# Picking the first eight experts of a head from an 8 by 8 grid of key sums

**Profiler page.** The page is one execution under the profiler, slowest core; times in us unless marked ns, Lnnn a source line. Parts: engine busy times, 40 slices in busy tenths (PEclk is TensorE's granted clock), DMA queues, the critical chain, the costliest instruction groups (busy, mean ns, idle before and its releaser), DMA issues.

```text
span 300.9 us, 3890 instructions; the slowest of 8 cores (293.7 to 300.9 us)
## 1 busy us (share of the span) xinstructions
PE 187.5 (62%) x1616; PEld 100.3 (33%) x1616; DVE 116.1 (39%) x270; ACT 42.2 (14%) x111; POOL 39.1 (13%) x43
## 2 busy tenths in 40 slices
PE   0699699569999987576788669500724242333324
PEld 0388588253475453211574217200100000000001
DVE  0810785407024031100310106898753545444453
ACT  2300310301026120111001102102100000000003
POOL 1000010000000000000000000574642433400000
PEclk9999899956999999955879656955555555555555
DMA  6979999999999999999999999499999999999990
GB/s 135 310 207 288 318 331 341 340 343 334 345 320 335 340 329 331 323 334 338 351 343 338 331 346 332 149 332 319 317 319 343 338 343 345 331 347 344 341 349 23
DMA packets 14621, 94.21 MB, mean 313 GB/s; under 512 B 2239, under 2 KB 2824, under 8 KB 3596
## 3 DMA queue, kind: packets, MB, share of 16 engines
q1 hardware_dynamic: 9852, 60.41, 60.7%
q0 software_dynamic: 4752, 33.56, 33.0%
HBM read 93.76 MB, written 0.20 MB: 312 GB/s over the span
## 4 chain that ended last, share of the span: by engine, by line
DMA 59%; PE 24%; DVE 6%; SPq 5%; issue 3%; ACT 1%; POOL 1%; DVEq 0%
DMA ring<-in_weights 31%; DMA ring<-in_experts,arena 24%; PE bank L319 19%; DMA onehot_sb<-in_onehot 2%; SPq L245 2%; DMA past_rows<-rows 2%; PE bank L569 1%; DVE arena L939 1%; DVE arena L875 1%; POOL ring L287 1%; SPq L262 1%; PE bank L423 1%; SPq L260 1%; PE bank L512 1%; DVE arena L872 1%
## 5 line engine op out<-in xcount | busy, mean ns | idle before, releaser
L319 PE MATMUL bank<-ring,arena 128*32 128x256 f32 (+3 forms) x704 | 69.2, 417 | 12.6 <-DMA ring<-in_weights 8.2
L569 PE MATMUL bank<-ring,arena 128*32 128x256 f32 x256 | 34.4, 634 | 66.8 <-DVE arena L931 66.7
L287 POOL DMA_INDIRECT ring<-in_experts,arena x33 | 36.6, 1109 | 180.4 <-DVE arena L914 146.7
L939 DVE SCALAR_TENSOR_TENSOR arena<-ring,arena 128x1024 f32<-128x1024 f32 x32 | 39.2, 1224 | 41.2 <-DMA ring<-in_experts,arena 41.0
L319 PEld LDWEIGHTS bank<-ring,arena 128*32 128x32 f32 (+1 forms) x704 | 32.6, 126 | 45.0 <-issue 24.3
L569 PEld LDWEIGHTS bank<-ring,arena 128*32 128x32 f32 x256 | 6.7, 142 | 94.0 <-DVE arena L931 93.8
L319 PE MATMUL bank<-arena,ring 128*128 128x256 f32 x128 | 32.4, 421 | 3.1 <-DMA ring<-in_weights 3.1
L319 PEld LDWEIGHTS bank<-arena,ring 128*128 128x128 f32 x128 | 27.2, 214 | 8.1 <-issue 3.6
L319 PE MATMUL bank<-ring,xg 128*32 128x256 f32 x192 | 16.8, 488 | 9.2 <-DMA ring<-in_weights 9.1
L711 ACT ACTIVATE arena<-arena 128x1 f32<-128x1 f32 x32 | 6.5, 203 | 79.8 <-DVE arena L939 79.8
L319 PEld LDWEIGHTS bank<-ring,xg 128*32 128x32 f32 x192 | 6.2, 130 | 18.0 <-DMA ring<-in_weights 11.8
(11 more groups left out here) (170 smaller groups left out, 151.4 us busy)
## 6 DMA issues: line engine op xcount, KB each, us to landing
ring<-in_weights SPq DMA_DIRECT2D x54, 1024.0 KB, 32.3
x_sb<-in_xT SPq DMA_DIRECT2D x2, 512.0 KB, 7.3
mem_sb<-in_mem SPq DMA_DIRECT2D x1, 1024.0 KB, 29.2
ring<-in_subkeys SPq DMA_DIRECT2D x2, 512.0 KB, 31.8
ring<-in_experts,arena POOLq DMA_INDIRECT x33, 32.9
arena<-past_rows SPq DMA_DIRECT2D x4, 56.0 KB, 6.7
out<-arena SPq DMA_DIRECT2D x1, 128.0 KB, 1.7
pack<-in_packed SPq DMA_DIRECT2D x1, 93.5 KB, 7.4
```

The lines of the kernel that those rows point to most:

```text
L287: pool.indirect_dma_start(dst, None, table, bass.IndirectOffsetOnAxis(ap=index.bitcast(u32), axis=0)).then_inc(here, 16)
L319: return nc.tensor.matmul(o, lhsT, rhs, start=start, stop=stop)
L569: last = nc.tensor.matmul(y[j * OWN:(j + 1) * OWN, 0:T].rearrange("p (b c) -> p b c", c=P), l["cd"][:, n % 4, :], v[:, j], start=False, st ...
L939: STT(out=l["junk"], in0=ring[:, slot(n), 0:D], scalar=1.0, in1=l["H"], op0=ALU.mult, op1=ALU.mult, accum_out=l["dots"][:, n:n + 1]).then_ ...
```

**Starting point.**

| | before |
|---|---|
| time, median of three runs | 300.67 us |
| the profiled execution: its span (core 2, the slowest), beside the measured 300.67 us | 300.9 us |
| spans of the eight cores | 293.7 to 300.9 us |
| busy: TensorE, VectorE, ScalarE, GpSimd | 62%, 39%, 14%, 13% |
| gathers on the chain of waits; weights on it | 24%; 31% of the span |
| core 2, 210 to 290 us: DMA share, rate | 1.00, 336 GB/s |
| core 7, 192 to 194 us: DMA share, rate | 1.01, 422 GB/s |
| one gather, GpSimd: busy, 33 of them | 1109 ns, 36.6 us |
| VectorE's first wait for a gather (core 2) | from 216.09 to 217.89 us |

**Task.**

```python
def peer(h, w_query, sub_keys, expert_u, expert_v):
    ...
        qh = (xc @ w_query).reshape(tc, PEER_HEADS, 2, PEER_HALF)
        sc = jnp.einsum('thcd,hcnd->thcn', qh, sub_keys).astype(jnp.float32)
        s_top, i_top = lax.top_k(sc, PEER_TOPK)
        cand = (s_top[..., 0, :, None] + s_top[..., 1, None, :]).reshape(tc, PEER_HEADS, PEER_TOPK * PEER_TOPK)
        cand_idx = (i_top[..., 0, :, None] * PEER_NKEYS + i_top[..., 1, None, :]).reshape(tc, PEER_HEADS, PEER_TOPK * PEER_TOPK)
        s_fin, pos = lax.top_k(cand, PEER_TOPK)
        e_idx = jnp.take_along_axis(cand_idx, pos, axis=-1)
        w = jax.nn.softmax(s_fin, axis=-1)
        u = expert_u[e_idx]
        act = jax.nn.gelu(jnp.einsum('td,thkd->thk', xc, u).astype(jnp.float32))
        coef = (w * act).astype(xc.dtype)
        return jnp.einsum('thk,thkd->td', coef, expert_v[e_idx])
```

**Modification.** For the first eight experts of a head, only the first eight keys of both lists are looked for, and the 64 sums of these are formed and searched. The replacement of those eight keys, the search for the second eight, and the 256 sums follow in the second half. The comparison with `key_no`, the product and the sum over it are 8 wide instead of 16 in the first half. `cand8`, 64 numbers wide, is new.

```diff
--- before.py
+++ after.py
@@ -160,7 +160,7 @@
                   ("sA", T), ("sB", T)]
         later = [("q", T), ("qT", KD, OWN), ("qk", D), ("qkT", KD, P), ("C", T), ("CT", TT, X_H * OWN), ("G", KD, X_H, OWN), ("o", T),
                  ("oT", KD, OWN), ("pq", T), ("qh", KD, OWN), ("H", D), ("sc2", 2, NKEY), ("sv", 2, PK),
-                 ("si", 2, PK), ("sif", 2, PK), ("cand", PK * PK), ("cand2", PK * PK),
+                 ("si", 2, PK), ("sif", 2, PK), ("cand8", 64), ("cand", PK * PK), ("cand2", PK * PK),
                  ("fv", STAGES, PK), ("pos", 8), ("ab", 2, 8), ("abf", 2, 8), ("eq", 2, 8, PK),
                  ("IJ", 2, 8), ("ef", 8), ("eidx", NSEL), ("last_f", 2), ("last_idx", 2), ("w", NSEL), ("wm", 2, STAGES), ("dots", NSEL),
                  ("act", NSEL), ("cd", 4, OWN), ("junk", D), ("ln", T), ("y", T)]
@@ -883,28 +883,33 @@
 
                 def si(a, b):
                     return lambda r: l["si"][:, r, a:b].bitcast(u32)
-                link(top8(both, lambda r: sc[:, r, :], lambda r: l["sv"][:, r, 0:8], si(0, 8)))
-                for r in both:
-                    last = nc.vector.match_replace(l["sc2"][:, r, :], l["sv"][:, r, 0:8], sc[:, r, :], LOWEST)
-                last.then_inc(S(f"sc{s}_read"), 1)
-                dve.wait_ge(S(f"sc{s}_read"), 1)
-                link(top8(both, lambda r: l["sc2"][:, r, :], lambda r: l["sv"][:, r, 8:PK], si(8, PK)))
-                nc.vector.tensor_copy(flat(l["sif"]), flat(l["si"]).bitcast(u32))
-                link(TTn(l["cand"].rearrange("p (a b) -> p a b", a=PK), over(l["sv"][:, 0, :], PK), across(l["sv"][:, 1, :], PK), ALU.add))
                 fv = l["fv"][:, s, :]
-                for half, src in enumerate((l["cand"], l["cand2"])):
+                for half, src in enumerate((l["cand8"], l["cand2"])):
                     k = slice(8 * half, 8 * half + 8)
-                    if half:
+                    grid = 8 * (half + 1)
+                    if half == 0:
+                        link(top8(both, lambda r: sc[:, r, :], lambda r: l["sv"][:, r, 0:8], si(0, 8)))
+                        nc.vector.tensor_copy(l["sif"][:, :, 0:8], l["si"][:, :, 0:8].bitcast(u32))
+                        link(TTn(src.rearrange("p (a b) -> p a b", a=8), over(l["sv"][:, 0, 0:8], 8), across(l["sv"][:, 1, 0:8], 8), ALU.add))
+                    else:
+                        for r in both:
+                            last = nc.vector.match_replace(l["sc2"][:, r, :], l["sv"][:, r, 0:8], sc[:, r, :], LOWEST)
+                        last.then_inc(S(f"sc{s}_read"), 1)
+                        dve.wait_ge(S(f"sc{s}_read"), 1)
+                        link(top8(both, lambda r: l["sc2"][:, r, :], lambda r: l["sv"][:, r, 8:PK], si(8, PK)))
+                        nc.vector.tensor_copy(flat(l["sif"]), flat(l["si"]).bitcast(u32))
+                        link(TTn(l["cand"].rearrange("p (a b) -> p a b", a=PK), over(l["sv"][:, 0, :], PK), across(l["sv"][:, 1, :], PK), ALU.add))
                         link(nc.vector.match_replace(src, fv[:, 0:8], l["cand"], LOWEST))
                     link(top8([0], lambda r: src, lambda r: fv[:, k], lambda r: l["pos"].bitcast(u32)))
 
-                    TS(l["ab"][:, 0, :].bitcast(u32), l["pos"].bitcast(u32), PK.bit_length() - 1, None, ALU.logical_shift_right)
-                    link(TS(l["ab"][:, 1, :].bitcast(u32), l["pos"].bitcast(u32), PK - 1, None, ALU.bitwise_and))
+                    TS(l["ab"][:, 0, :].bitcast(u32), l["pos"].bitcast(u32), grid.bit_length() - 1, None, ALU.logical_shift_right)
+                    link(TS(l["ab"][:, 1, :].bitcast(u32), l["pos"].bitcast(u32), grid - 1, None, ALU.bitwise_and))
                     link(nc.vector.tensor_copy(flat(l["abf"]), flat(l["ab"]).bitcast(u32)))
-                    eq = l["eq"].rearrange("p c k a -> p (c k) a")
-                    link(TTn(eq, over(flat(l["abf"]), PK), across(key_no, 2 * 8), ALU.is_equal))
-                    link(TTn(l["eq"], l["eq"], l["sif"].unsqueeze(2).to_broadcast([P, 2, 8, PK]), ALU.mult))
-                    link(nc.vector.tensor_reduce(flat(l["IJ"]), eq, AX.X, ALU.add))
+                    eq = l["eq"][:, :, :, 0:grid]
+                    eq_rows = l["eq"].rearrange("p c k a -> p (c k) a")[:, :, 0:grid]
+                    link(TTn(eq_rows, over(flat(l["abf"]), grid), across(key_no[:, 0:grid], 2 * 8), ALU.is_equal))
+                    link(TTn(eq, eq, l["sif"][:, :, 0:grid].unsqueeze(2).to_broadcast([P, 2, 8, grid]), ALU.mult))
+                    link(nc.vector.tensor_reduce(flat(l["IJ"]), eq_rows, AX.X, ALU.add))
                     link(STT(out=l["ef"], in0=l["IJ"][:, 0, :], scalar=float(NKEY), in1=l["IJ"][:, 1, :], op0=ALU.mult, op1=ALU.add))
                     if (s, half) == (STAGES - 1, 1):
                         link(TS(l["last_f"][:, 0:1], l["ef"][:, 7:8], 2.0, None, ALU.mult))
```

**After the run.** The kernel needs nearly the same time, 0.48% less.

| | before | after |
|---|---|---|
| time, median of ten runs each | 300.76 us | 299.33 us |
| ratio, 95% interval | | 0.9952 (0.993 to 0.9975) |
| profiled execution: own time, and its span | span 300.9 us | 301.13 us, span 298.7 us (core 1) |
| spans of the eight cores, and their mean | 293.7 to 300.9, 297.9 us | 293.1 to 298.7, 295.6 us |
| first search of the scores to first gather, every core | 7.11 us | 4.25 to 4.26 us |

The account below looks back on a forecast made before the run. The prediction took the kernel to be bound by transfers where the change acts: 2.8 us earlier first indices times 0.75 gives 2.1 us, nothing from the second head, so 298.5 us, range 297.2 to 300.2.

Parts of the forecast that it names:

- The kernel is bound by transfers here: From about 196 us to the gathers' end, DMA engines are full; the end moves with when the gathers fill them.
- The first indices come 2.8 us earlier: Way to the first eight experts: 1.8 us from match-replace and second search, 0.4 and 0.6 us from narrower operations.
- The hole shrinks from 4.1 to about 1.3 us: Idle transfer time on the slowest core, 188 to 194 us, falls from 4.1 to about 1.3 us.
- A quarter of the hole is already used by neighbours, so a factor of 0.75: While some cores idle, others move about 420 GB/s instead of 336, so 2.8 times 0.75 gives 2.1 us.
- Nothing comes from the second head: Stage two's picks shorten about as little as their extra work; VectorE catches up with the gathers at 216 us anyway.
- The way to the slower side, the second head's scores pushed back: Early gathers delay the last two weight pieces, second head's scores and picks beyond the slack: 301.8 us; chance of slower 0.05.

**Why the time fell by half of what the earlier gathers seemed to offer.**

A gain of 2.1 us was forecast, to 298.5 us; 1.43 us was measured, to 299.33 us. The main cause of the 1.43 us is that the first gather starts 2.86 us earlier after the first head's scores (4.25 instead of 7.11 us, on all eight cores) and so fills a hole (transfer time that is missing, because the DMA share is below 1.00) between the last weights and the experts, in a kernel whose transfers are full from there to the end of the gathers. With the changed kernel's first gather held back on GpSimd to 7.45 us after the first search of the scores, and all else as changed, the time was 301.81 us against 301.35 us of the kernel before: nothing of the gain was left. Held back to 10.78 us, it was 304.76 us. The changed kernel itself ran in another set of runs, in which the kernel before took 300.76 us.

**The kernel is bound by transfers here.** Right. Moving the first gather, and the row behind it, by 3.33 us moved the mean span (over the eight cores and all runs) by 3.41 us, with VectorE's work the same.

**The first indices come 2.8 us earlier.** Right: 2.86 us, of which the match-replace and second search are 1.8 us, three operations at 64 instead of 256 elements 0.6 us (0.22 instead of 0.42 us each) and three at 128 another 0.4 us (0.29 instead of 0.42 us each).

**The hole shrinks from 4.1 to about 1.3 us.** This is the step that failed. 4.1 us was the hole of the slowest core of one execution, counted from 188 to 194 us, and that execution was longer than any of 29 later ones. A core whose hole is 0.9 or 1.7 us long cannot gain 2.8 us. Over all cores, from 174 to 204 us, the hole was 3.00 us before and 1.03 us after; two other kernels whose first gather came as late, 7.11 and 7.45 us after the first search, had 2.39 us each. So the mean hole shrank by 1.4 to 2.0 us and not by 2.8. Which core is the slowest changes from run to run, and the time is that core's: after the change core 1, the slowest of the profiled execution, still had 2.2 us.

**A quarter of the hole is already used by neighbours, so a factor of 0.75.** Too harsh. From the first gather at 7.45 us to that at 10.78 us the mean hole grew by 3.72 us and the mean span by 3.41 us, a factor of 0.92, measured where the hole is open on every core. What the eight cores moved together says the same. Set against their rate from 210 to 280 us (2704 to 2734 GB/s), stretch by stretch, each core in its own time, the missing transfer time is 2.7 us before the change where the shares give 3.0, and 2.5 and 6.0 us with the first gather at 7.45 and 10.78 us: 3.4 us apart, as the mean spans are. So neighbours use about a tenth of the hole and not a quarter. The two terms together gave 2.1 us. A mean shrinkage between 1.4 and 2.0 us times 0.92 is 1.3 to 1.8 us, and 1.43 us was measured. The hole was sized too large and the factor too small, so that the forecast came as near as it did is partly luck: 2.8 us with 0.92 would have been 2.6 us. The rate of about 420 GB/s on single cores was real, but it is no measure of what comes back at the end.

**Nothing comes from the second head.** Nothing was seen: with the new way of picking in the second head alone the ratio was 0.9993 (0.9965 to 1.0021).

**The way to the slower side, the second head's scores pushed back.** The risk named was that the early gathers share the engines with the last weights and so delay these scores and the picks behind them, for 301.8 us. They did come later on some cores: 203.8, 204.4 and 206.5 us on cores 4, 5 and 7, where the kernel before has 196.1, 198.9 and 196.9 us. It cost nothing that shows. On core 7 the first dot product began at 218.6 instead of 213.1 us, but the DMA share there, in stretches of 5 and 10 us, was 0.97 to 1.00 from 200 to 240 us. Nor was the reason given the main one. From the first search to the end of the second head's projection, which needs those weights, these cores took 10.8, 10.0 and 10.3 us, where the kernel before has 10.0, 9.6 and 10.2 us. Most of the delay lay in a wait on ScalarE, as the last section shows.

The gain has a knee, at or above the 4.25 us of the change. Time from the first search to the first gather, and the mean span of all runs:

| first gather after | mean span | time against before |
|---|---|---|
| 0.25 us (first eight numbers made beforehand) | 295.42 us | 0.9957 |
| 4.25 us (the change) | 295.30 us | 0.9952 |
| 7.11 us (before) | 296.30 us | 1 |
| 7.45 us (changed, first gather held back) | 296.52 us | 1.0025 |
| 10.78 us (held back twice as long) | 299.93 us | 1.0126 |

From 7.45 to 10.78 us a microsecond of delay costs 1.02 us of mean span, and 0.89 us by the median times. From 4.25 to 7.11 us it costs 0.50 us by the times (1.43 us for 2.86, with 0.3 to 0.7 us inside the interval). The mean spans give 0.35 us there, but the row of the change comes from other runs, in which the kernel before was 0.6 us faster, so its mean span is the less comparable. Below 4.25 us nothing can be seen. That the price rises with the delay is clear between the first and the last rows only; its size in between is rough.

**What to carry to other kernels.**

In a kernel bound by transfers, a shorter chain of small operations pays only as far as it fills a hole in the transfers, so size the hole on every core and over more than one execution before pricing the change: here the slowest core of the one trace had the largest hole, and not the usual one. Then expect a knee: here a delay cost about a microsecond for each one while the hole was open everywhere, about half of that as it closed on one core after the other, and nothing that could be seen beyond. Work that can go behind the first release of a long row of transfers should go there, and the cheapest test of such a gain is to hold back that release alone.

**What the runs showed of the hardware.**

**Single cores reached about 420 GB/s around the hole.** Before the change, core 7 moved 418 and 422 GB/s in the two stretches from 190 to 194 us, in which core 6 had a share of 0.30 and 0.73 and core 2 one of 0.10 and 0.39; from 210 to 280 us all eight lay between 336 and 339 GB/s. From 192 to 194 us the eight together moved 2628 GB/s, close to the 2704 GB/s of the later stretch, with two of them far from full. But core 5 also reached 418 GB/s there, beside core 4 with a share of 0.97 and 340 GB/s, so an idle neighbour is not the whole reason (each core's stretches are in its own time). The Trainium skill (HBM Reference, Specifications) says that two cores share a memory domain, with about 358 GB/s for each when both stream and about 425 GB/s for one alone. The steady rate lies 5% to 6% below the first figure. The 418 and 422 GB/s lie near the second, although no core was alone.

**ScalarE stood for 11.7 us with its input ready.** On core 7 after the change, ScalarE in time (start, length, line, wait ahead) and the same for TensorE:

```profile
184.17 1.26 ACT L701 ACTIVATE arena<-bank,stat 128x512 f32<-128x512 f32 x2 [3.99 <-PE bank L319]
203.49 0.47 ACT L612 ACTIVATE arena<-bank,stat 128x256 f32<-128x256 f32 x1 [18.06 <-remote]
```

```profile
189.91 1.85 PE L319 MATMUL bank<-ring,xg 128*32 128x256 f32 x16 [1.25 <-issue]
204.11 0.66 PE L358 MATMUL bank<-pack,arena 128*128 128x128 f32 x2 [12.35 <-ACT arena L612]
```

TensorE ended the second head's projection at 191.8 us, and the ScalarE activation that reads it began at 203.5 us, 11.7 us later. The same instruction waited 6.1 us on this core before the change, for TensorE. In the profiled execution after the change such a wait showed on all four cores of one die (11.3 to 18.1 us in all, 2.6 to 12.0 us of it after the projection had ended), and on the same four cores with the numbers made beforehand (14.8 to 15.4 us, there at the activation before); on none of the eight with the gathers held back. The profile names only another core or an unknown queue as what ended the wait.

Waits of that kind are not new with the change. Before it, on core 5, TensorE's last matmuls of the second head's scores began at 192.5 us and ended at 193.7 us, and VectorE's search of them began only at 198.9 us; with the gathers held back to 7.45 us, core 7 had 192.8, 194.0 and 200.2 us. On the other die the search begins 0.13 us after those matmuls begin. VectorE of core 5 before the change:

```profile
198.93 0.50 DVE L872 MAX8 arena<-bank 128x8 f32<-128x128 f32 x2 [7.76 <-remote]
```

On core 7 after the change, the stretch from 184 to 188 us has one transfer of the instruction queue among the first gathers:

```profile
q0 software_dynamic: 7, 0.06, 14.4%
q8 instruction: 1, 0.02, 2.1%
```

One could think that ScalarE waited for its next block of instructions behind the gathers. The trace does not bear this out: that transfer moved between 185.0 and 185.25 us, before the wait began, and the next one of this queue between 209.25 and 209.5 us, after it had ended. No run took such a transfer away, so the cause stays open. The Trainium skill (Runtime: NRT & Kernel Launch, Instruction fetch mechanics) says that each engine's instructions are refilled in blocks of 16 KiB over a DMA queue, and that the cost is mostly hidden. The size agrees with the 0.02 MB of the transfer; whether a refill was hidden here no run shows.
